# Paced chunks at the split of a norm's output: the products with the weights' low part moved behind all others

### Which function is being tuned?

```
n = rms_norm(h, norm1_w);  proj = n @ w_in            (1024 x 6176)
mix = [ssd_branch(proj), short_conv_branch(proj)]
h = h + mix @ w_out
n = rms_norm(h, norm2_w)
h = h + (silu(gate) * up) @ w_ffn_down,   [gate, up] = dwconv3(n @ w_ffn_up)
```

### What does the change do?

In `gemm_paced` the products with `weights_lo` leave the loop over tiles. They come last, after the last product with a low input, in the same order of tiles, and the last of them signals `chunk_done`. On DVE the part of the low weights that was written between the inputs (stages 1, 6, 7, 8) is written after the last low input. No instruction is added or removed.

```diff
@@ gemm_paced (PE)
                     for m in range(2):
                         wh, wl = tile(c, k * 256 + m * P)
-                        last = add(right[m], wh, nl[:, k, :], False, i == 7)
-                    return last
+                        add(right[m], wh, nl[:, k, :], False, i == 7)
 
                 for i, k in enumerate(TRANSPOSED):
                     if i % 4 == 0:
                         high(c, cx, i // 4)
-                        low(c, cx, i // 4)
                     pe.wait_ge(n_hi, base + (i + 1))
                     for m in range(2):
                         wh, wl = tile(c, k * 256 + m * P)
                         add(left[m], wh, nh[:, k, :], i == 0 and (m == 0 or right is not left))
-                        add(left[m], wl, nh[:, k, :])
                     if i >= 2:
                         by_low_input(i - 2)
                 by_low_input(6)
-                by_low_input(7).then_inc(chunk_done, 1)
+                by_low_input(7)
+                for i, k in enumerate(TRANSPOSED):
+                    if i % 4 == 0:
+                        low(c, cx, i // 4)
+                    for m in range(2):
+                        wh, wl = tile(c, k * 256 + m * P)
+                        last = add(left[m], wl, nh[:, k, :], False, i == 7)
+                last.then_inc(chunk_done, 1)
@@ input_lo (DVE)
                 for i, k in enumerate(TRANSPOSED):
-                    if r == 0 and i == 4:
-                        split_lo(0, 0, halves=(1,))
                     dve.wait_ge(n_hi, r * 8 + (i + 1))
                     stt(out=nl[:, k, :], in0=half(acc[k // 2], k % 2), scalar=p1(weight, k), in1=nh[:, k, :].bitcast(f32),
                         op0=MUL, op1=SUB).then_inc(n_ready, 1)
+                if r == 0:
+                    split_lo(0, 0, halves=(1,))
@@ shifted_lo (DVE)
                     if i:
                         low(i - 2)
                         low(i - 1)
-                    if i == 4 and rest is not None:
-                        if r % 2:
-                            split_quarter(*rest, 3)
-                        else:
-                            split_lo(*rest, halves=(1,))
                 low(6)
                 low(7)
+                if rest is not None:
+                    if r % 2:
+                        split_quarter(*rest, 3)
+                    else:
+                        split_lo(*rest, halves=(1,))
```

### What does the profiler show before the change?

The page is one execution under the profiler, slowest core; times in us unless marked ns, Lnnn a source line. Parts: engine busy times, 40 slices in busy tenths (PEclk is TensorE's granted clock), DMA queues, the critical chain, the costliest instruction groups (busy, mean ns, idle before and its releaser), DMA issues.

```text
span 1680.5 us, 27054 instructions
## 1 busy us (share of the span) xinstructions
PE 1662.5 (99%) x10683; PEld 1481.4 (88%) x10690; DVE 1331.1 (79%) x2077; ACT 980.9 (58%) x1631; POOL 64.4 (4%) x79
## 2 busy tenths in 40 slices
PE   9999999999999999999999999999999999999998
PEld 7999888888999988888899889888879988978886
DVE  7877678888877758888899998766679999786666
ACT  5567556565757656666644875545454487555444
POOL 2000000000200000000000011000000000100000
PEclk9999999999999999999999999999999999999999
DMA  7665555555556646555466454656547645466553
GB/s 241 187 190 176 180 172 195 183 199 163 176 176 190 189 161 203 190 197 190 162 203 200 151 188 154 212 188 196 180 148 225 203 150 176 156 208 200 187 190 100
DMA packets 237788, 308.11 MB, mean 183 GB/s; under 512 B 6531, under 2 KB 198749, under 8 KB 237661
## 3 DMA queue, kind: packets, MB, share of 16 engines
q1 hardware_dynamic: 237353, 306.26, 56.7%
q10 hardware_dynamic: 308, 0.12, 0.0%
HBM read 301.04 MB, written 1.11 MB: 180 GB/s over the span
## 4 chain that ended last, share of the span: by engine, by line
PE 88%; DVE 8%; ACT 2%; issue 1%; POOL 0%; POOLq 0%; DVEq 0%; ACTq 0%
PE ring_banks L542 65%; PE bank L542 17%; DVE weights_lo L1671 3%; DVE conv_sums L2110 1%; PE bank L872 1%; PE bank L981 1%; PE bank L992 1%; PE ring_banks L784 1%; ACT weights_hi L1231 1%; PE bank L880 0%; PE bank L832 0%; PE bank L1017 0%; ACT decay L1317 0%; PE bank L797 0%; DVE pair L2241 0%
## 5 line engine op out<-in xcount | busy, mean ns | idle before, releaser
L1671 DVE TENSOR_TENSOR weights_lo<-raw_weights,weights_hi 128x1024 fp32r<-128x1024 f32 (+1 forms) x550 | 643.5, 1211 | 98.4 <-ACT weights_hi L1231 97.2
L542 PE MATMUL ring_banks<-input_parts,weights_hi 128*128 128x256 f32 (+1 forms) x4000 | 691.6, 325 | 5.3 <-DVE weights_lo L1671 2.0
L1231 ACT ACTIVATE weights_hi<-raw_weights 128x1024 fp32r<-128x1024 f32 (+1 forms) x552 | 544.2, 1036 | 194.3 <-PE bank L542 94.9
L542 PEld LDWEIGHTS ring_banks<-input_parts,weights_hi 128*128 128x128 f32 x4000 | 592.8, 190 | 67.8 <-issue 9.9
L542 PE MATMUL ring_banks<-input_parts,weights_lo 128*128 128x256 f32 x2752 | 373.7, 283 | 0.0
L542 PEld LDWEIGHTS ring_banks<-input_parts,weights_lo 128*128 128x128 f32 x2752 | 356.7, 191 | 7.3
L542 PE MATMUL bank<-weights_hi,hidden_hi 128*128 128x512 f32 x432 | 111.3, 392 | 0.0
L542 PE MATMUL bank<-weights_hi,hidden_lo 128*128 128x512 f32 x432 | 110.0, 389 | 0.0
L542 PE MATMUL bank<-weights_lo,hidden_hi 128*128 128x512 f32 x432 | 109.9, 389 | 0.0
L2110 DVE SCALAR_TENSOR_TENSOR conv_sums<-conv_padded,params_second_layer,conv_sums 128x256 f32<-128x256 f32 x240 | 99.2, 480 | 0.0
L542 PEld LDWEIGHTS bank<-weights_hi,hidden_lo 128*128 128x128 f32 x432 | 81.1, 188 | 16.9
(11 more groups left out here) (267 smaller groups left out, 1703.8 us busy)
## 6 DMA issues: line engine op xcount, KB each, us to landing
raw_weights<-in_w_in SPq DMA_DIRECT2D x103, 1024.0 KB, 5.3
raw_weights<-in_w_ff SPq DMA_DIRECT2D x64, 1024.0 KB, 5.5
raw_weights<-in_w_ffn_up SPq DMA_DIRECT2D x44, 1024.0 KB, 5.1
raw_weights<-in_w_ffn_down SPq DMA_DIRECT2D x22, 1024.0 KB, 4.9
raw_weights<-in_w_out SPq DMA_DIRECT2D x16, 1024.0 KB, 5.2
squares<-decay_rows SPq DMA_DIRECT2D x16, 512.0 KB, 4.7
raw_weights<-in_w_o SPq DMA_DIRECT2D x8, 1024.0 KB, 5.1
pair<-pair SPq DMA_DIRECT2D x64, 64.0 KB, 2.9
```

The lines of the kernel that those rows point to most:

```text
L542: return mm(o, w, x, start=first, stop=last, skip_group_check=True)
L1231: A(whi[:, t, i * n:(i + 1) * n], raw[:, s, i * n:(i + 1) * n], ACT.Copy).then_inc(hi_done, 1)
L1671: tt(wlo[:, t, r], raw[:, s, r], whi[:, t, r].bitcast(f32), SUB).then_inc(w_ready, 1)
```

### How long did it take before?

| what | value |
|---|---|
| median of three runs | 1683.14 us (1682.93 to 1683.48) |
| the profiled execution's own time | 1682.33 us |
| its span, first to last instruction | 1680.5 us |
| busy: PE (matmul) | 1662.5 us, 99% |
| busy: PEld (weight load, beside PE) | 1481.4 us, 88% |
| busy: DVE | 1331.1 us, 79% |
| busy: ACT | 980.9 us, 58% |
| DMA, mean rate | 183 GB/s |
| granted TensorE clock, mean | 0.998 |

### What was predicted before the run?

TensorE's stream of products, without slack outside the norms, was taken to bound the kernel, so delays of eight paced chunks reach the end. Their terms sum to 5.37 us; 1683.14 + 5.4 gives 1688.5 us, range 1686.3 to 1690.2.

### Did it help?

Run time stayed within half a per cent, up by 0.33%.

| | before | with the change |
|---|---|---|
| median | 1683.31 us (1682.93 to 1683.78, 7 runs) | 1688.58 us (1687.87 to 1690.38, 7 runs) |
| ratio, with its 95% interval | | 1.0033 [1.0022, 1.0043] |
| the profiled execution | 1682.33 us, span 1680.5 | 1688.11 us, span 1686.3 |
| granted TensorE clock, mean | 0.998 | 0.998 |

The kernel is 5.3 us slower; the forecast was 1688.5, 5.4 us more. First the page: the span, the busy times, and the two groups of products that the change touches.

The account below looks back on a forecast made before the run.

Parts of the forecast that it names:

- What bounds it: Whole program: TensorE never waits outside the norms, so delay at each of eight paced chunks' ends reaches the end in full.
- The terms: Per stage, the paced chunk's end comes later by 0.20 to 1.23 us, 5.37 us in all.
- The restart: TensorE's first product behind a wait takes 0.10 us more; without restarts the sum would be 0.8 us lower.
- What is given back: Stages 1, 6, 7, 8: moving VectorE's split removes waits, such as ACT's 0.34 us in stage 6 and TensorE's 0.67 in stage 7.
- The late split and the queues: Stage 7's moved split has 0.4 us margin; four loads issue about 2.4 us later, costed at nothing, at most 1.0 us.
- (a): Stages 1 to 4: VectorE's slowness absorbs TensorE's delay, leaving 3.3 us from stages 5 to 8, 1686.4 us; chance 0.06.
- (b): Stages 1, 6, 7, 8: removed waits return 2.5 us and lost filler costs nothing, 1680.7 us; chance 0.03.
- (c): All eight stages: waits lower TensorE's clock, the 16 closing products each 0.13 us longer, 16 us, 1705 us; chance 0.03.
- The upper end of the range: Whole kernel: 1690.2 us; the late load alone was put at 1689.5, run spread at 0.4 either way.
- What I said the profile would show: TensorE busy near 1662, span up 5.4, more idle for ACT, none for low weights; stage 5's first low-weight product at 829.7.

Follow-up runs that it names:

- e2: Kernel before with VectorE's part alone: splits behind the last low input, TensorE keeping low-weight products with each tile; 1696.58 us, ratio 1.0079.
- e1: Kernel before with TensorE's new order alone, VectorE still writing low weights between its inputs; 1691.0 us, ratio 1.0048.
- e8: e2 plus ten products of zeros in each of the four waits (stages 1, 6, 7, 8); 1691.9 us, ratio 1.0052 against the kernel before.
- e3: Kernel before with the change in stages 2, 3 and 4 only; 1684.54 us, ratio 1.0008.
- e7: Kernel before with splits right behind VectorE's last result ScalarE awaits, TensorE reordered to hold back only what would wait (stages 1, 6, 7, 8); 1680.83 us, ratio 0.9987.
- e6: Kernel before with TensorE's waits for low-weight halves moved behind the first product of tiles 0 and 4; 1682.48 us, ratio 0.9998.
- e4: Kernel before with the change in stages 5 to 8 only, on both engines; 1685.87 us, ratio 1.0018.
- e5: The change, but low-weight products of tiles 0 to 3 stay beside their tiles, only those of 4 to 7 last; 1682.97 us, ratio 1.0000 against before.

### Why was the prediction right?

**What bounds it.** "Whatever delays the end of a paced chunk should reach the end in full" held: the row of starts in the first table grows by each stage's own term, and the stages' sum, 5.29, is the difference of the medians, 5.27. The profiled execution of the change lies 5.78 above that of before; 0.35 of this is the later start. That forecast and median agree to 0.1 us is in part luck: the medians can't be told apart that finely, since the change's runs alone scatter over 2.5 us. What carries the account are the terms of the stages.

**The terms.** Predicted and measured, in us:

| stage | 1 | 2 | 3 | 4 | 5 | 6 | 7 | 8 | sum |
|---|---|---|---|---|---|---|---|---|---|
| predicted | 0.20 | 0.74 | 0.75 | 0.40 | 1.23 | 0.86 | 0.33 | 0.86 | 5.37 |
| measured | 0.07 | 0.73 | 0.73 | 0.47 | 1.22 | 0.86 | 0.34 | 0.87 | 5.29 |

The form "release of the binding tile + products still to come + restart" is confirmed in six of eight stages to 0.02 us. Two terms were off, with opposite signs, so that by luck the sum came nearer than they did. In stage 1 I had let ACT's copy of tile 4 start at 14.05 as before; it started at 14.29, which less the 0.35 is 13.94, and what hangs on it came 0.13 us sooner. In stage 4 I had let tile 6 alone bind; tile 7 comes a trifle late as well and costs 0.07 us.

**The restart.** I kept 0.10 us from one row against a rule of the Trainium skill ("TensorE: Matmul & The Clock Gate", specification table: weight loads are pulled ahead of products in flight). By it the sum would have been 0.8 us less, 4.6. The sum measured is 5.29. In stage 5 tile 7's copy ends at 830.58 + 0.42 = 831.00, the release is at 831.05, eight products take 0.96 and lead to 832.01; the first product with low weights starts at 832.10, so 0.09 us is the restart. In e2 (stage 8, clock at 1.00) the first product behind the wait took 0.39 us and the next started 0.23 us later, not 0.12. The rule does not show itself behind a wait.

**What is given back.** That VectorE's part returns something in stages 1, 6, 7 and 8 is shown by e1, 2.58 us dearer in the stages than the change. It returns it only together with TensorE's part: alone it costs 14.3 us (e2), 8.8 where the clock does not fall (e8). In stage 7 of before TensorE waited for the split itself: it ended at 1253.13 + 1.22 = 1254.35, the product started at 1254.45. ACT's wait and this one ended with the move. The effects of the two parts, 7.86 and 14.3, do not add up to the change's 5.29; each makes the other's price.

**The late split and the queues.** The margin in stage 7 was 0.47 us, where I had 0.4. The load of the fourth chunk was issued at 18.0 and took 5.8 us to land, so it was there at 23.8; I had 17.8, 5.3 and 23.1. The answer for line L414, 17.0 to 18.5 us, and the timeline's row of ACT's split of that chunk:

```profile
L414 SPq DMA_DIRECT2D raw_weights<-in_w_in x1: 390/390/390, 18.0 to 18.0; - x1
...
DMA to landing us min/median/max: 5.8/5.8/5.8
```

```profile
24.09 2.00 ACT L1235 ACTIVATE weights_hi<-raw_weights 128x1024 fp32r<-128x1024 f32 x2
```

ACT came at 24.09 and waited for nothing, so the cost of nothing held, but the margin of 0.5 us was 0.3 in fact. A transfer that takes half a microsecond longer here would have been a cost.

**The rivals.** (a) *The first stack absorbs its part* is refuted by e3's trace: 1.95 us lost there arrive at stage 5. The medians alone (interval from none to 0.17%) would not have refuted it. (b) *Faster* is refuted by the sign, and its condition, tiles at most 0.48 us apart, was not met (its price, 2.5 us, was also added up wrongly: the waits that it names, 0.77 + 0.67 + 2 x 0.34, are 2.1); but its idea, the waits for low weights given back with no filler lost, is what e7 does for 2.2 us in the stages, 2.0 in the medians. (c) *The clock falls* did not happen in the change: the mean clock is 0.998 in both profiles. Its evidence in the trace was thin, since inside a paced chunk nothing there had waited longer than 0.77 us; e2 shows that with idle times of 2.4 to 2.9 us the clock does fall, in three places of four. The upper end of the range, 1690.2, is 0.3 above what its own terms give (1689.5 + 0.4); nothing hung on it.

**What I said the profile would show.** In stage 5 the first product with low weights was to start at 829.7 on before's clock: 832.10 less the 2.38 us by which the stage came later is 829.72. The wait for low weights vanished, as said. That the idle time for ACT would grow "from near nothing" was not exact: 1.9 of before's 5.3 us were for L1280 already, and now it is 3.9 for it and 2.2 for the first stack's line. One sign was wrong: "PE busy time stays near 1662". It is 1667.1. Part of it is records that the trace of before lacks (10683 of 10690: e6, with all of them and nearly before's span, has 1664.3). The rest is how the page counts: a product is shown with 0.28 us where its pitch is 0.12, which covers 0.16 us of a wait, and the restart of 0.10 counts as busy. From the second to the third group of stage 5 the starts are 828.62 - 827.41 = 1.21 us apart for six products, 0.49 more than 0.72, and 0.17 is shown as idle. Shorter waits than about 0.27 us, of which there are two behind it in each of stages 5 to 8, show in no row at all, only in the distance of the starts.

**What stays open.** The runs of the change scatter over 2.5 us, those of before over 0.9 beside it (1.1 to 1.6 beside the experiments), e1's over 1.3 and e4's over 1.2. e4's narrow spread fits the idea that the later load of stage 1 makes the scatter, but e8 has that load too and scatters over 1.4 only. The start of tile 0 in stage 1 lies 0.07 to 1.34 us later than before's in the profiles of all variants, whatever they change. No run tells why.

### What carries over to other kernels?

Products whose operands have long been there are filler: in a loop that follows a producer they belong beside each tile, and held back to the end they cost their own time once more, as far as the engine outruns the producer; here the filler of the first four tiles was enough, but for 0.25 us in stage 5 (e5). Work on the producer's side that nobody waits for yet should neither stand ahead of the result that its neighbour wants next nor at the very end, but right behind that result (e7). And the cost of such a reordering can be worked out from starts and pitches of a few rows, per stage; idle times of the page are not enough for it.

### What did the runs show of the hardware that I had not expected?

The granted clock fell to 0.50 behind idle times of TensorE of 2.68 us (e2, stage 1), fell behind 2.91 us (stage 7, 0.64 over the stretch) and behind 2.38 us (stage 6, 0.71 over the stretch), while behind another wait with the same 2.38 us (stage 8) it stayed at 1.00. All four are of one execution. Full speed is 2.4 GHz, 0.50 of it 1.2 GHz. Against e8, with the same waits, the three stages took 2.5, 1.5 and 1.5 us longer. The Trainium skill ("TensorE: Matmul & The Clock Gate", part 1) says that the throttled clock is the default and activity releases it. The trace agrees as far as it goes: e2's products come back to their pace in each place, and ten products with zeros in the wait (e8) kept the clock at 1.00 and took 4.7 us off.

The place of a wait within a tile is worth 0.14 to 0.23 us a stage (e6): one product more ahead of it, and it fills what was idle.
